# Second norm's rows: scaled and weighted in one VectorE operation, transposed by a DMA

## The edit

The weights of the second norm are loaded once as rows, the same in all partitions (`g2b`), and multiplied by 32 there. VectorE computes `x * root * weight` in one operation straight from the residual's float32 rows to bf16 rows in `xs` (before: ScalarE scaled them, and VectorE applied the weights after the transpose). A transposing DMA issued by SP takes these rows from `xs` to the tile's columns of `XT`. Its completion is what the gate and up products, and the next writer of the `xs` buffer, wait for; each transposing DMA also waits until the one before has landed. TensorE's transposes, ScalarE's scaling and the use of PSUM bank 2 for them are gone.

```diff
@@ SP
+            def columns2(j):
+                t = ORDER[j]
+                n = rows(t)
+                w.wait_ge("dve_xs2", j)
+                columns2_landed(w, j - 1)
+                e.dma_start_transpose(out=XT[:, :, xcol(t):xcol(t) + n], in_=xs[:n, j % 2, 0:D]).then_inc(
+                    S["d_t2%d" % (j % 2)], 16)
...
+            w.wait_ge("pe_pv", SIDX)
+            e.dma_start(out=g2b[:, :], in_=n2.partition_broadcast(128)).then_inc(S["d_g2b"], 16)
             for i in range(3, NORD + 3):
                 if i >= 4:
                     store_x1(i - 3)
+                    columns2(i - 3)
                 if 4 <= i < NORD - 1:
                     x1_stored(w, i - 3)
-                    w.wait_ge("act_xs2", i - 3)
                     load_x(L_RES + i, x_rows(ORDER[i + 1]), rows(ORDER[i + 1]))
@@ helper
+        def columns2_landed(w, j):
+            for r in range(2):
+                if (j - r) // 2 + r > 0:
+                    w.wait_ge("d_t2%d" % r, 16 * ((j - r) // 2 + r))
@@ TensorE
-            def norm2_tr(j):
-                n = rows(ORDER[j])
-                w.wait_ge("act_xs2", j)
-                w.wait_ge("dve_xt2", j - 1)
-                pv = pbf(2).rearrange("p (k n) -> p k n", k=8)
-                for kc in range(8):
-                    ins = e.transpose(out=pv[:, kc, :n], in_=xs[:n, j % 2, kc * 128:(kc + 1) * 128],
-                                      identity=ident[:n, :n])
-                ins.then_inc(S["pe_tr2"], 1)
...
-                w.wait_ge("dve_xt2", i - 4)
                 project(i, 2, 2, "pe_v")
...
-                if i >= 4:
-                    norm2_tr(i - 3)
...
-                w.wait_ge("dve_xt2", chunk_place(c))
+                columns2_landed(w, chunk_place(c))
...
-            norm2_tr(last - 2)
             gate_up(1)
             gate_up(2)
             gate_up(3)
-            norm2_tr(last - 1)
...
             gate_up(6)
-            norm2_tr(last)
@@ ScalarE
-                w.wait_ge("pe_tr2", j - 2)
+                columns2_landed(w, j - 2)
                 e.activation(out=xs[:n, j % 2, 0:D + 1], in_=X[:n, (L_RES + j - 1) % 4, :], func=AF.Square,
                              accum_out=stat[:n, t, 2:3]).then_inc(S["act_sq2"], 1)
-            def scale2(j):
-                t = ORDER[j]
-                n = rows(t)
-                w.wait_ge("pool_r2", j)
-                w.wait_ge("act_sq2", j)
-                e.activation(out=xs[:n, j % 2, 0:D], in_=X[:n, (L_RES + j - 1) % 4, 0:D], func=AF.Copy,
-                             scale=stat[:n, t, 3:4]).then_inc(S["act_xs2"], 1)
@@ VectorE
-            def columns2(j):
+            def rows2(j):
                 t = ORDER[j]
                 n = rows(t)
-                w.wait_ge("pe_tr2", j)
-                e.tensor_tensor(out=XT[:, :, xcol(t):xcol(t) + n],
-                                in0=pbf(2).rearrange("p (k n) -> p k n", k=8)[:, :, :n],
-                                in1=g2.unsqueeze(2).to_broadcast([128, 8, n]), op=ALU.mult).then_inc(S["dve_xt2"], 1)
+                w.wait_ge("pool_r2", j)
+                w.wait_ge("act_sq2", j)
+                w.wait_ge("dve_g2", 1)
+                e.scalar_tensor_tensor(out=xs[:n, j % 2, 0:D], in0=X[:n, (L_RES + j - 1) % 4, 0:D],
+                                       scalar=stat[:n, t, 3:4], in1=g2b[:n, :], op0=ALU.mult,
+                                       op1=ALU.mult).then_inc(S["dve_xs2"], 1)
```

More of the change, by code:

```diff
@@ L138 @@
     "pe_tr1", "pe_h", "pe_c", "pe_b", "pe_q", "pe_k", "pe_v", "pe_g", "pe_qtr", "pe_ktr", "pe_sc", "pe_pv", "pe_kv",
-    "pe_rotr", "pe_skv", "pe_wo0", "pe_wo1", "pe_tr2", "pe_gate", "pe_up", "pe_dn0", "pe_dn1", "pe_dz", "pe_zs",
+    "pe_rotr", "pe_skv", "pe_wo0", "pe_wo1", "pe_gate", "pe_up", "pe_dn0", "pe_dn1", "pe_dz", "pe_zs",
     "act_sq1", "act_xs1", "act_hsb", "act_cacc", "act_csq", "act_Sbf", "act_sg", "act_QK", "act_mixt",
-    "act_sq2", "act_xs2", "act_silu", "act_ysq", "act_zsq",
+    "act_sq2", "act_silu", "act_ysq", "act_zsq",
     "dve_id", "dve_par", "dve_eps", "dve_gf", "dve_xs1", "dve_xt1", "dve_u", "dve_c1", "dve_c2", "dve_mix", "dve_rq", "dve_rk", "dve_v",
-    "dve_gs", "dve_c", "dve_gr", "dve_ro", "dve_sa", "dve_pt", "dve_xa0", "dve_xa1", "dve_xt2",
+    "dve_gs", "dve_c", "dve_gr", "dve_ro", "dve_sa", "dve_pt", "dve_xa0", "dve_xa1", "dve_xs2", "dve_g2",
     "dve_qtm", "dve_s0t", "dve_ht", "dve_xd0", "dve_xd1", "dve_ze", "dve_zx", "dve_zg", "dve_zs", "dve_zo", "dve_yo",
@@ L151 @@
     "d_wret", "d_wout", "d_smP", "d_s0bf", "d_s00", "d_s01",
-    "d_gu0", "d_gu1", "d_gu2", "d_wd", "d_gf",
+    "d_gu0", "d_gu1", "d_gu2", "d_wd", "d_gf", "d_g2b", "d_t20", "d_t21",
     "o_x0", "o_x1", "o_x2", "o_x3", "o_y0", "o_y1", "o_y2", "o_y3", "d_xz", "d_gz", "d_pairs", "o_z0", "o_z1", "o_nrs0", "o_nrs1", "o_nc", "o_nrp",
@@ L220, in build_nc @@
     scT = din("scT", [128, 4 * 32]); srT = din("srT", [8, 128, 512])
-    par_d = din("par", [128, 32]); nf = din("nf", [D])
+    par_d = din("par", [128, 32]); nf = din("nf", [D]); n2 = din("n2", [D])
     cwb = din("cwb", [4, 128, 3 * 8 * 128])
@@ L272, in build_nc @@
     QTmB = R2.bf(4 * 512).rearrange("p (c h n) -> p c h n", c=4, h=8)
+    R2.back(2 * R2.at - 4 * D)
+    g2b = R2.f32(D)
     km = R2.bf(2 * 1024).rearrange("p (r h s e) -> p r h s e", r=2, h=8, s=2)
@@ L357, in build_nc @@
     g1 = par[:, 0:8]
-    g2 = par[:, 8:16]
     rng = par[:, 16:20]
@@ L454, in sync_prog @@
             e.dma_start(out=nrpT, in_=S32[:, :, :].rearrange("p h e -> p (h e)")).then_inc(S["o_nrp"], 16)
-            w.wait_ge("pe_tr2", 17)
+            columns2_landed(w, 17)
             e.dma_start(out=gf[:, :], in_=nf.partition_broadcast(128)).then_inc(S["d_gf"], 16)
-            w.wait_ge("act_xs2", 17)
             for j, t in enumerate(DOWN[:ZJ]):
@@ L928, in gate_up @@
                 elif k == GU_DRAIN + 2:
-                    w.wait_ge("dve_xt2", last)
                     w.wait_ge("act_mixt", last)
@@ L1085, in act_prog @@
                     square2(i - 3)
-                    scale2(i - 3)
                 if i >= 2:
@@ L1116, in act_prog @@
             silu(0)
-            scale2(last - 2)
             square_centred(last)
@@ L1120, in act_prog @@
             silu(1)
-            scale2(last - 1)
             silu(2)
@@ L1127, in act_prog @@
             silu(5)
-            scale2(last)
             for k in range(6, NGU):
@@ L1340, in dve_prog @@
                     residual(i - 2, 0)
+                if i == 3:
+                    w.wait_ge("d_g2b", 16)
+                    e.tensor_scalar(out=g2b[:, :], in0=g2b[:, :], scalar1=32.0, scalar2=None,
+                                    op0=ALU.mult).then_inc(S["dve_g2"], 1)
                 masked_scores(i)
@@ L1344, in dve_prog @@
                 if i >= 4:
-                    columns2(i - 3)
+                    rows2(i - 3)
                 if i == SIDX:
@@ L1374, in dve_prog @@
             residual(last - 1, 1)
-            columns2(last - 2)
+            rows2(last - 2)
             hidden(1)
@@ L1379, in dve_prog @@
             hidden(3)
-            columns2(last - 1)
+            rows2(last - 1)
             hidden(4)
@@ L1385, in dve_prog @@
             hidden(6)
-            columns2(last)
+            rows2(last)
             for k in range(7, NGU):
@@ L1453 @@
     shared = {
-        "meta": f(meta_tokens), "par": par, "nf": f(final_norm_g),
+        "meta": f(meta_tokens), "par": par, "nf": f(final_norm_g), "n2": f(norm2_g)[0],
         "cwb": cwb, "wretb": wretb, "woutb": woutb, "gub": gub, "wdb": wdb,
```

## What the kernel has to compute

```python
def _rmsnorm(x, g):
    y = x * lax.rsqrt(jnp.mean(x * x, axis=-1, keepdims=True) + EPS)
    return y * g

xn = _rmsnorm(x, norm1_g)                      # D_MODEL = 1024
z = xn @ w_in                                  # 3*512 columns of convolution, 4*512 of retention
# conv_out: gated short convolution; ret_out: retention in chunks of 128, normed, gated
x = x + jnp.concatenate([conv_out, ret_out], axis=-1) @ w_out
xn = _rmsnorm(x, norm2_g)                      # the norm that the change touches
x = x + (jax.nn.silu(xn @ w_gate) * (xn @ w_up)) @ w_down     # D_FF = 2816
y = _rmsnorm(x, final_norm_g)
```

## Baseline

| | |
|---|---|
| median of 3 runs | 826.37 us (826.22 to 944.18) |
| span of the profiled execution | 825.7 us (slowest core; the others 821.5 to 825.4) |
| TensorE matmuls busy | 797.7 us, 97% |
| VectorE busy | 372.5 us, 45% |
| ScalarE busy | 240.9 us, 29% |
| GpSimd busy | 200.2 us, 24% |
| mean granted TensorE clock | 0.995 |
| chain that ended last | 89% TensorE, 3% DMA, 3% VectorE |

### Its profile

One profiled execution on the slowest core, in us unless ns is written; L12 is line 12 of the kernel. 1 busy time (PEld: TensorE's weight loads), 2 busy tenths in 40 slices (PEclk: granted clock), 3 DMA queues, 4 the chain that ended last, 5 costly groups with the idle time before them and its releaser, 6 DMA issues.

```text
span 825.7 us, 14009 instructions; the slowest of 8 cores (821.5 to 825.7 us)
## 1 busy us (share of the span) xinstructions
PE 797.7 (97%) x5034; PEld 429.8 (52%) x5034; DVE 372.5 (45%) x587; ACT 240.9 (29%) x453; POOL 200.2 (24%) x240
## 2 busy tenths in 40 slices
PE   3899998999999999999999999999999999999996
PEld 2786445455555555555555555555555544444442
DVE  4687676877878778632222222222222222322222
ACT  3487212354444544431111111111111101111111
POOL 5014018687775464401010010100000000000000
PEclk9999999999999999999999999999999999999998
DMA  8775957165322222126525343332211022232311
GB/s 181 163 250 126 192 81 128 50 143 168 140 93 94 99 78 77 52 59 156 99 52 98 56 81 74 64 65 34 44 27 26 1 80 102 102 124 106 126 54 64
DMA packets 24467, 78.58 MB, mean 95 GB/s; under 512 B 2816, under 2 KB 4736, under 8 KB 23632
## 3 DMA queue, kind: packets, MB, share of 16 engines
q0 software_dynamic: 8528, 27.92, 19.8%
q1 hardware_dynamic: 15648, 49.63, 17.7%
q10 hardware_dynamic: 224, 0.15, 0.1%
HBM read 86.01 MB, written 19.60 MB: 128 GB/s over the span
## 4 chain that ended last, share of the span: by engine, by line
PE 89%; DMA 3%; DVE 3%; issue 2%; POOL 1%; ACT 1%; DVEq 0%; SPq 0%; POOLq 0%; ACTq 0%
PE pb L933 19%; PE pb L937 19%; PE pb L978 18%; PE pb L723 13%; PE pb L832 7%; PE pb L714 6%; DMA sb_X<-xp 2%; DMA sb_wd<-cwb 1%; PE pb L706 1%; PE pb L850 1%; PE pb L822 1%; PE pb L986 1%; PE pb L841 1%; DVE sb_ht L1244 1%; DVE sb_ht L1247 1%
## 5 line engine op out<-in xcount | busy, mean ns | idle before, releaser
L1364 DVE TENSOR_TENSOR sb_ht<-pb,sb_sgate 128x422 bf16<-128x422 f32 (+1 forms) x110 | 65.9, 599 | 246.4 <-PE pb L937 246.4
L933 PE MATMUL pb<-sb_xt,sb_gu 128*128 128x422 bf16 (+1 forms) x880 | 175.5, 342 | 0.5 <-DVE sb_wd L1310 0.5
L937 PE MATMUL pb<-sb_xt,sb_gu 128*128 128x422 bf16 (+1 forms) x880 | 175.5, 342 | 0.0
L978 PE MATMUL pb<-sb_wd,sb_ht 128*128 128x512 bf16 x704 | 152.1, 379 | 0.0
L1111 ACT ACTIVATE sb_sgate<-pb 128x422 f32<-128x422 f32 (+1 forms) x110 | 57.5, 523 | 244.9 <-PE pb L933 244.8
L723 PE MATMUL pb<-sb_ht,sb_xt 128*128 128x512 bf16 (+2 forms) x560 | 127.2, 380 | 0.3
L937 PEld LDWEIGHTS pb<-sb_xt,sb_gu 128*128 128x128 bf16 x880 | 85.5, 97 | 72.2
L933 PEld LDWEIGHTS pb<-sb_xt,sb_gu 128*128 128x128 bf16 x880 | 85.3, 97 | 72.3 <-issue 0.7
L978 PEld LDWEIGHTS pb<-sb_wd,sb_ht 128*128 128x128 bf16 x704 | 68.9, 98 | 83.0
L714 PE MATMUL pb<-sb_xt,sb_wd 128*128 128x512 bf16 (+3 forms) x672 | 91.0, 295 | 2.2 <-DVE sb_xt L1162 2.2
L723 PEld LDWEIGHTS pb<-sb_ht,sb_xt 128*128 128x128 bf16 (+2 forms) x560 | 53.2, 98 | 58.6 <-issue 1.2
(11 more groups left out here) (118 smaller groups left out, 727.8 us busy)
## 6 DMA issues: line engine op xcount, KB each, us to landing
sb_X<-xp SPq DMA_DIRECT2D x32, 512.0 KB, 4.4
yp<-sb_X SPq DMA_DIRECT2D x32, 512.0 KB, 2.7
sb_gu<-gub POOLq DMA_DIRECT2D x22, 512.0 KB, 6.4
sb_X<-yp SPq DMA_DIRECT2D x16, 512.0 KB, 3.3
sb_wd<-wdb POOLq DMA_DIRECT2D x11, 512.0 KB, 8.4
sb_ht<-wretb POOLq DMA_DIRECT2D x4, 1024.0 KB, 22.6
sb_wd<-cwb POOLq DMA_DIRECT2D x12, 256.0 KB, 10.1
sb_wd<-srT SPq DMA_DIRECT2D x8, 256.0 KB, 3.0
```

The lines of the kernel that those rows point to most:

```text
L933: ins = e.matmul(PB[bg][:, :c1 - c0], lhsT=GU[:, f % 3, kc, 0:128], rhs=XT[:, kc, 16 + c0:16 + c1], start=(kc == 0), stop=(kc == 7))
L937: ins = e.matmul(PB[bu][:, :c1 - c0], lhsT=GU[:, f % 3, kc, 128:256], rhs=XT[:, kc, 16 + c0:16 + c1], start=(kc == 0), stop=(kc == 7))
L978: ins = e.matmul(PB[bk][:n, :], lhsT=HT[:, f, mcol(t):mcol(t) + n], rhs=WD[:, f, cb * 512:(cb + 1) * 512], start=(f == 0), stop=(f == NFF ...
L1364: e.tensor_tensor(out=HT[:, f, c0:c1], in0=PB[gu_banks(k)[1]][:, :c1 - c0], in1=sgate[:, k % 2, :c1 - c0], op=ALU.mult).then_inc(S["dve_ht ...
```

## A guess before measuring

The prediction took TensorE to bound the changed stretches: 826.4 us, less 7.5 for removed transposes, plus 4.9 for two drain stalls, gave 823.8 us, between 818 and 850; chances 0.02 faster, 0.72 within 2%, 0.26 slower.

## Measured

The edit cost 0.95% of the run time.

| | before | after |
|---|---|---|
| median of 4 runs | 826.88 us | 834.95 us |
| ratio to before | | 1.0095 (95% interval 1.0079 to 1.011) |
| TensorE matmuls busy, profiled execution | 797.7 us | 792.9 us |
| span of the profiled execution | 825.7 us | 831.9 us |

The kernel became slower by 0.95%, about 8 us, though TensorE has less work. One run of each kernel was slow as a whole (944.18 and 854.5 us); the ratio leaves these out, and the medians of the others are 826.37 and 833.66 us. The slowest core counts: after, the spans of the eight cores are 823.8 to 831.9 us, before 821.5 to 825.7 us.

A forecast was written before the change was run, and what follows sets the result against it.

The forecast's parts named there:

- the sentence that in a step of 13 us the DMA is hidden: Retention steps: SP's added 256 KB DMA per step costs nothing, as nothing needs its columns before the gate products.
- The drain's stall: Drain, gate item 8: waits T - 1.2 us for tile 16's columns, 3.8 us at the likeliest T of 5 us.
- landing time T: Time of one transposing DMA from issue to landing: estimated at 3 to 8 us, likeliest 5.
- The forecast's other stall, at gate item 3: Drain, gate item 3: waits T - 3.9 us for tile 14's columns, 1.1 us at the likeliest T.
- the forecast's counter-case: Transposing DMA longer than a step, ScalarE's squares wait, every step stretches: about 955 us at T = 20, 838 at 12.
- The saving: TensorE, retention steps and first gate and up products: 17 groups of transposes removed give back about 7.5 us, at most 10.2.
- no change worth counting: VectorE: trades an operation of 1.18 us for one of 1.29 us, taken as no cost.

## Looking back

### Why the prediction was wrong on the direction

The forecast was 823.8 us, 2.6 us faster; measured were 834.95 us, 8 us slower. The time lay in the forecast range of 818 to 850 us and within 2%, but by luck: the range reached up for DMAs longer than a step, and these did not come.

**The main cause was not in the forecast.** SP runs its program in order. The new wait for the scaled rows and the transposing DMA stand ahead of the store and the reload of the sample state. In the step in which GpSimd also issues 1.5 MB of gate and up weights (170.57 us), the store went out 6.2 us later than before (175.00 instead of 168.82 us), SP then waited 12.1 us for it to land (before at most 4.1 us), and the reload went out at 187.66 instead of 171.03 us. VectorE waited 5.6 us for it and TensorE 4.4 and 1.15 us. Behind the wait the clock was lower: a group of eight matmuls took 3.17 us instead of 1.90. With the state's store and reload issued ahead of the transposing DMA and of the residual's load behind it, the kernel took 827.9 us and 1.000 of the kernel before instead of 1.0095, so this was worth 7 to 8 us. With SP's order left and the weights loaded two steps later the stall came two steps later (835.09 us): it needs the order and the burst together. With a plain DMA in the place of the transposing one the stall and the time stayed (835.17 us), so the kind of DMA is not the cause. The failed step is the sentence that in a step of 13 us the DMA is hidden, as nothing needs its columns before the gate products. That is true of its columns; what stands behind it in its queue was needed within a step.

**The drain's stall was forecast, and too small at its place.** The forecast had T - 1.2 us at gate item 8 for a landing time T; with the measured T of 3.1 us this gives 1.9 us, and 2.6 us were measured, mostly as VectorE began the scaling 0.85 us behind the start of gate item 7, not 0.41 us. The lower clock behind the wait, which the sum left out, made the item 1.5 us longer on the slowest core (4.4 instead of 2.86 us to the next); two of the eight cores had the wait without this loss. Together 4.1 us. With the scaling moved ahead of one VectorE operation the wait was gone; this gave 3 to 4 us alone (831.9 us), and 4.5 us when the state's order was mended too (827.9 to 823.4 us). The forecast's other stall, at gate item 3, did not come: it was T - 3.9 us, and T was 3.1 us.

**The landing time T was over-estimated, as a rule.** It was taken as 3 to 8 us, likeliest 5; the median is 3.1 us. The Trainium skill says (Advanced Engine Details and Errata, "X-Bar Transpose (TRN2)") that transposing DMAs are as fast as regular ones on this chip; the runs agree for this shape: 3.1 us transposing, 3.1 us plain with rows of the same 256 bytes. The stretched steps of the forecast's counter-case (20 us for each DMA) did not occur; only the first one, that of the 64 sample rows beside the weight loads, took 13.8 us.

**The saving was over-estimated: 4 of 7.5 us came.** Seventeen groups of transposes at 0.44 us were to give 7.5 us, on the ground that TensorE bounds the steps. With both stalls mended the kernel took 823.4 us against 827.7 us before, 4.3 us less. The traces of these two kernels show where (core 3; the others are within 0.15 us of it in each part, but for one whose first part is 0.7 us longer). The three groups in the drain gave 1.3 us (gate items 0 to 10 in 36.5 instead of 37.8 us). The seven steps from 244 us, with seven groups, took 85.72 instead of 88.22 us, and each of the last five 12.18 instead of 12.60 us, 0.42 us less. The group ahead of the first gate item gave nothing: TensorE waits 1.1 us for VectorE there, before 0.5 us. And the seven steps to 244 us, with six groups, took 90.97 instead of 91.26 us. There VectorE and GpSimd had only 0.2 us to spare: their round took 12.85 us beside TensorE's step of 13.04 us. The new VectorE operation took 1.52 us in these steps, 0.31 us more than the one that it replaced; the round grew to 13.02 us, and TensorE waited four times for GpSimd's keys, 1.0 us in sum. The forecast had put this exchange at nothing, "no change worth counting". The first of these steps even took 0.4 us more; in it VectorE scales the rows of weights once, 0.93 us, and TensorE waits 0.3 us for VectorE. This account is read from the traces; no run shortened VectorE's part to test it.

**The books.** Saved 4.3 instead of 7.5 us; lost 7 us to the late state and 4.1 us in the drain: 826.9 - 4.3 + 7 + 4.1 = 833.7 us, against 834.95 us measured.

### What to carry to other kernels

Before an instruction with a wait is put on a DMA queue's program, list what stands behind it there and when that is needed; the transfer being off the critical path says nothing of its followers. Look for the step in which another queue issues its largest burst, and take landing times from there (13.8 us here), not from the median (3.1 us). Where work is moved off a full TensorE, look how much the next engine's round has to spare (0.2 us here, less than the 0.44 us taken away), and price the few places where the result is consumed at once, with the clock behind each wait. Here two waits cost more than the whole gain, and two moves gave 12 us back.

### What the runs showed of the hardware

- A transposing DMA of 128 x 1024 bf16 between two places of SBUF lands in 3.1 us and occupies SP for 1.24 us, a plain one of the same bytes lands in 3.1 us and occupies SP for 0.60 us (medians). Issued just behind 1.5 MB of weight loads, the one of 64 rows took 13.8 us (128 KB, transposing) and 12.7 us (64 KB, plain).
- A wait of 2.6 us of TensorE was followed on the slowest core by eight matmuls in 2.98 us instead of 1.60, then by the full rate within one item, and cost 4.1 us. Six of the eight cores showed such a slowing, two did not and lost the 2.6 us alone.
- TensorE's eight back-to-back transposes of 128 x 128 are worth 0.42 to 0.44 us of its time where TensorE bounds the step, though their rows read 0.61 us busy: a group started at 352.39 us and the next one at 352.83 us, before its modelled end.
- The same VectorE operation (float32 rows of 128 x 1024, two products, to bf16) took 1.52 us in the steps that carry the sample state and 1.27 us in the later ones; no run shows why.
